# The sample tile's products as pairs of 64 stationary columns, and its memory numerators from queries laid out per batch

**Trace summary.** The page is one execution under the profiler, slowest core; times in us unless marked ns, Lnnn a source line. Parts: engine busy times, 40 slices in busy tenths (PEclk is TensorE's granted clock), DMA queues, the critical chain, the costliest instruction groups (busy, mean ns, idle before and its releaser), DMA issues.

```text
span 2773.4 us, 19814 instructions
## 1 busy us (share of the span) xinstructions
PE 1595.0 (58%) x6033; PEld 904.8 (33%) x6033; DVE 1943.4 (70%) x2692; ACT 279.3 (10%) x622; POOL 1105.8 (40%) x644
## 2 busy tenths in 40 slices
PE   7997998768997756976676666455495000000000
PEld 3454662223444425655555555111132000000000
DVE  0123187765786575687777778786657999999998
ACT  0021120000111000111111111000010000000000
POOL 0000003222444142134333334123315888888885
PEclk9999999999998778988888888667798555555555
DMA  8986779998999799999999998879977999999997
GB/s 260 323 271 229 272 267 388 414 414 330 351 405 354 292 372 401 320 372 391 391 400 384 375 402 348 272 288 331 402 272 319 422 422 422 422 422 422 422 422 307
DMA packets 263310, 990.95 MB, mean 357 GB/s; under 512 B 31273, under 2 KB 56558, under 8 KB 179392
## 3 DMA queue, kind: packets, MB, share of 16 engines
q0 software_dynamic: 92160, 671.13, 59.6%
q1 hardware_dynamic: 165904, 317.29, 32.6%
q10 hardware_dynamic: 5168, 1.60, 0.2%
HBM read 978.63 MB, written 19.77 MB: 360 GB/s over the span
## 4 chain that ended last, share of the span: by engine, by line
PE 38%; DMA 21%; POOL 18%; DVE 11%; issue 5%; SPq 5%; ACT 1%; DVEq 0%; POOLq 0%
POOL arena L1880 18%; PE ps L789 15%; DMA arena<-in_peer_v_dram,arena 6%; DMA arena<-in_w_in_dram 6%; DMA arena<-in_cache_nsa_kv_dram 5%; PE ps L859 4%; PE ps L390 3%; DVE arena L1328 3%; PE ps L1025 2%; SPq L595 2%; PE ps L747 2%; PE ps L393 2%; SPq L596 2%; PE ps L1001 1%; PE ps L421 1%
## 5 line engine op out<-in xcount | busy, mean ns | idle before, releaser
L1880 POOL DMA_INDIRECT arena<-in_peer_u_dram,arena x320 | 512.1, 1600 | 1074.7 <-DVE arena L1325 634.0
L1325 DVE CUSTOM_DVE_ANT_0 arena<-arena 128x2048 bf16<-128x2048 f32 x320 | 733.3, 2292 | 171.3 <-DMA arena<-in_peer_u_dram,arena 167.0
L1880 POOL DMA_INDIRECT arena<-in_peer_v_dram,arena x320 | 593.5, 1855 | 562.9 <-DVE arena L1328 196.8
L1328 DVE SCALAR_TENSOR_TENSOR arena<-arena 128x2048 f32<-128x2048 f32 x260 | 611.3, 2351 | 90.0 <-DMA arena<-in_peer_v_dram,arena 52.0
L789 PE MATMUL ps<-arena 128*128 128x512 f32 (+3 forms) x1248 | 554.6, 598 | 72.9 <-DMA arena<-in_w_in_dram 53.9
L789 PEld LDWEIGHTS ps<-arena 128*128 128x128 f32 (+1 forms) x1248 | 210.6, 184 | 387.3 <-issue 364.2
L859 PE MATMUL ps<-arena 128*128 128x512 f32 (+1 forms) x384 | 196.8, 668 | 24.6 <-DMA arena<-in_w_out_dram 24.2
L747 PE MATMUL ps<-arena 128*128 128x512 f32 x288 | 135.3, 622 | 52.1 <-DMA arena<-in_peer_v_dram,arena 50.4
L390 PE MATMUL ps<-arena 128*128 128x128 f32 x512 | 76.5, 324 | 95.0 <-DMA arena<-in_cache_nsa_kv_dram 95.0
L1025 PEld LDWEIGHTS ps<-arena 128*128 128x128 f32 x1024 | 117.2, 193 | 3.8 <-issue 3.8
L1025 PE MATMUL ps<-arena 128*128 128x128 f32 x1024 | 117.6, 276 | 0.0
(11 more groups left out here) (338 smaller groups left out, 1563.9 us busy)
## 6 DMA issues: line engine op xcount, KB each, us to landing
arena<-in_w_in_dram SPq DMA_DIRECT2D x96, 1024.0 KB, 7.5
arena<-in_w_out_dram SPq DMA_DIRECT2D x48, 1024.0 KB, 7.0
arena<-in_peer_wq_dram SPq DMA_DIRECT2D x48, 1024.0 KB, 6.0
arena<-in_cache_nsa_kv_dram SPq DMA_DIRECT2D x128, 384.0 KB, 8.5
arena<-in_cache_nsa_kv_dram SPq DMA_DIRECT2D x128, 128.0 KB
arena<-in_state_win_kv_dram SPq DMA_DIRECT2D x32, 256.0 KB, 21.8
out_s_win_dram<-in_state_win_kv_dram SPq DMA_DIRECT2D x8, 1008.0 KB, 8.0
arena<-in_peer_u_dram,arena POOLq DMA_INDIRECT x320, 10.2
```

The lines of the kernel that those rows point to most:

```text
L1325: nc.vector.tensor_tensor_reduce(out=PROD, in0=rows_in, in1=H[t], scale=1.0, scalar=0.0, op0=ALU.mult, op1=ALU.add, accum_out=DOTS[:, c:c ...
L1328: nc.vector.scalar_tensor_tensor(out=ACC[t], in0=rows_in, scalar=GG[:, t, c:c + 1], in1=ACC[t], op0=ALU.mult, op1=ALU.add).then_inc(g_used, 1)
L1880: nc.gpsimd.indirect_dma_start(BUF[SLOT[p]], None, tables[kind], bass.IndirectOffsetOnAxis(EIDX[:, t, c:c + 1].bitcast(U32), 0)).then_inc( ...
```

**Old kernel.**

| | before |
|---|---|
| median of 3 runs | 2774.0 us (2772.99 to 2776.54) |
| the profiled execution | 2775.33 us |
| its span | 2773.4 us |
| mean granted TensorE clock | 0.786 of full speed |
| PE busy | 1595.0 us (58%) |
| PE weight load busy | 904.8 us (33%) |
| DVE (vector) busy | 1943.4 us (70%) |
| ACT (scalar) busy | 279.3 us (10%) |
| POOL (GpSimd) busy | 1105.8 us (40%) |
| moved by DMA | 990.95 MB, mean 357 GB/s |

**Computes.**

```python
def hybrid_layer(x, ...):
    z = rmsnorm(x, norm1_g) @ w_in                      # (rows, 6200)
    ...
    q = nq.reshape(B, S, NSA_KV_HEADS, NSA_GROUP, HEAD_DIM)
    o_cmp, o_sel, o_win, nsa_rows, win_state = nsa_fn(q, kv)   # scores q.k per kv head
    ...
    # mLSTM, per batch b and head h: C is the carried memory (128 x 128)
    num = a[..., None] * jnp.einsum('bhtd,bhde->bhte', qq, C) + jnp.einsum('bhts,bhse->bhte', wqk, vv)
    ...
    x = x + jnp.concatenate([y_a, y_b, y_c], axis=-1) @ w_out
    x = x + peer(rmsnorm(x, norm2_g), pwq, psub, pu, pv)

def peer_block(x, wq, subkeys, u, v):
    q = (x @ wq).reshape(T, PEER_HEADS, 2, PEER_DKEY // 2)
    s = jnp.einsum('thcd,hcnd->thcn', q, subkeys)
    ...                                                 # top 16 of each half, top 16 of their sums
    act = jax.nn.gelu(jnp.einsum('td,thkd->thk', x, u[eidx]))
    return jnp.einsum('thk,thkd->td', g * act, v[eidx])
```

**Change tried.** Three kinds of products with 64 stationary columns are split in two. In the projection and in the query projection of tile 2, the 512 moving columns are taken as two halves of 256: one product writes them to rows 0 to 63 of the result bank, the other to rows 64 to 127. In the attention's scores the two head pairs, which were summed in one result from zero-padded queries, each write their own 64 rows. The 64 sample rows of `x` are held twice, on both row halves, so that the scaling on eviction has its factors on both.

In the mLSTM of tile 2 the queries of each head are laid out per batch, with zeros in the other batches' columns. Eight products accumulate over the batches into one 64x128 result, where two products of 512 columns gave all batches' results for all rows, which were then masked and summed on the vector engine. Loads of tile 2 are also put in another order: the state vectors and the rows of the attention branches are asked for earlier, three of the memory loads later.

```diff
+HC = WC // 2
...
-        VB, QCM = (mem3(R_Z + ZC + 1024 * n, DEC_B, DH) for n in (1, 2))
+        VB = mem3(R_Z + ZC + 1024, DEC_B, DH)
+
+        QM = [mem3(R_Z + ZC + 2048 + 512 * (h % 2), DEC_B, 64) for h in range(MH)]
+        QM_OWN = [mem3(R_Z + ZC + 2048 + 512 * (h % 2), DEC_B, 72)[:, :, 0:8] for h in range(MH)]
...
+                half = [slice(64 * hp, 64 * hp + 64) for hp in range(2)]
                 for hp in range(2):
-                    last = nc.tensor.matmul(ps[:, 6, :], QB[:, hp], KTG[:, hp], start=(hp == 0), stop=(hp == 1))
+                    last = nc.tensor.matmul(ps[half[hp], 6, :], QB[:, hp, half[hp]], KTG[:, hp], start=True, stop=True)
...
-                    nc.tensor.matmul(ps[:, 7, 0:128], QB[:, hp], CK[:, hp], start=(hp == 0), stop=(hp == 1))
+                    nc.tensor.matmul(ps[half[hp], 7, 0:128], QB[:, hp, half[hp]], CK[:, hp], start=True, stop=True)
...
-                        last = nc.tensor.matmul(ps[:, g, :], QB[:, hp], (PTB, KTG)[g % 2][:, hp], start=(hp == 0), stop=(hp == 1))
+                        last = nc.tensor.matmul(ps[half[hp], g, :], QB[:, hp, half[hp]], (PTB, KTG)[g % 2][:, hp], start=True, stop=True)
...
-                        sp.dma_start(XS[rows(2)], x_rows[2]).then_inc(ld_xs, 16)
+                        for x in range(2):
+                            sp.dma_start(XS[64 * x:64 * x + 64], x_rows[2]).then_inc(ld_xs, 16)
...
                     sp.wait_ge(t_pv, 7 * DEC_B + 7)
+                    sp.dma_start(N32[0:32], state_mlstm_n[0].rearrange("b h d -> (b h) d")).then_inc(ld_m, 16)
+                    sp.dma_start(M0B[0:8], state_mlstm_m[0]).then_inc(ld_m, 16)
+                    branches(DEC_B - 1)
                     for h in range(3):
                         sp.dma_start(MC[h], state_mlstm_C[0].rearrange("b h d e -> h d b e")[h]).then_inc(ld_mc, 16)
-                    branches(DEC_B - 1)
-                    sp.dma_start(N32[0:32], state_mlstm_n[0].rearrange("b h d -> (b h) d")).then_inc(ld_m, 16)
-                    sp.dma_start(M0B[0:8], state_mlstm_m[0]).then_inc(ld_m, 16)
...
+                if t == 2:
+
+                    sp.wait_ge(st_or, 48 * DEC_B + 48)
+                    for n in range(3):
+                        sp.dma_start(OS[n][0:64], branch_out[n].rearrange("b q h d -> (b q) (h d)")).then_inc(ld_os, 16)
                 out_weights(0, 12 if t < 2 else 4)
...
                 if t == 2:
-
-                    sp.wait_ge(st_or, 48 * DEC_B + 48)
-                    for n in range(3):
-                        sp.dma_start(OS[n][0:64], branch_out[n].rearrange("b q h d -> (b q) (h d)")).then_inc(ld_os, 16)
...
-                        for bank, lhs, m in zip(banks, (XT, XTS), (P, 64)[:t + 1]):
-                            for k in range(KS * s, KS * s + KS) if i < NFULL else range(KT):
-                                w, n = (RING[:, s, k - KS * s, :], WC) if i < NFULL else (TAILW[:, k, :], TAIL)
-                                last = nc.tensor.matmul(ps[0:m, bank, 0:n], lhs[:, k, 0:m], w, start=(k == 0), stop=(k == KT - 1))
+                        for k in range(KS * s, KS * s + KS) if i < NFULL else range(KT):
+                            w, n = (RING[:, s, k - KS * s, :], WC) if i < NFULL else (TAILW[:, k, :], TAIL)
+                            last = nc.tensor.matmul(ps[:, banks[0], 0:n], XT[:, k, :], w, start=(k == 0), stop=(k == KT - 1))
+                        if t and i < NFULL:
+
+                            for k in range(KS * s, KS * s + KS):
+                                for x in range(2):
+                                    last = nc.tensor.matmul(ps[64 * x:64 * x + 64, banks[1], 0:HC], XTS[:, k, :],
+                                                            RING[:, s, k - KS * s, HC * x:HC * x + HC], start=(k == 0), stop=(k == KT - 1))
+                        elif t:
+                            for k in range(KT):
+                                last = nc.tensor.matmul(ps[0:64, banks[1], 0:TAIL], XTS[:, k, :], TAILW[:, k, :], start=(k == 0), stop=(k == KT - 1))
...
-                        for j in range(2):
-                            last = nc.tensor.matmul(ps[0:64, m_memory + j, :], MQT[:, h, 0:64], MC[h][:, 4 * j:4 * j + 4], start=True, stop=True)
+                        pe.wait_ge(v_qm, h + 1)
+                        for b in range(DEC_B):
+                            last = nc.tensor.matmul(ps[0:64, m_memory, 0:DH], QM[h][:, b], MC[h][:, b], start=(b == 0), stop=(b == DEC_B - 1))
...
                             for k in range(KS):
-                                last = nc.tensor.matmul(ps[0:64, 4 + c % 2, :], XT[:, KS * s + k, 0:64], RING[:, s, k, :],
-                                                        start=(s == 0 and k == 0), stop=(s == 3 and k == KS - 1))
+                                for x in range(2):
+                                    last = nc.tensor.matmul(ps[64 * x:64 * x + 64, 4 + c % 2, 0:HC], XT[:, KS * s + k, 0:64],
+                                                            RING[:, s, k, HC * x:HC * x + HC], start=(s == 0 and k == 0), stop=(s == 3 and k == KS - 1))
...
-                        nc.scalar.activation(STAGE[rows(2), 0:w], ps[rows(2), banks[1], 0:w], ACT.Copy, scale=rstd[rows(2), N1[2]]
-                                             ).then_inc(a_zs, 1)
+                        both, n = (slice(0, P), HC) if i < NFULL else (rows(2), w)
+                        nc.scalar.activation(STAGE[both, 0:n], ps[both, banks[1], 0:n], ACT.Copy, scale=rstd[both, N1[2]]).then_inc(a_zs, 1)
                         act.wait_ge(a_zs, i + 5)
-                        act.dma_start(z_rows[:, o:o + w], STAGE[rows(2), 0:w]).then_inc(st_z, 16)
+                        for x in range(2 if i < NFULL else 1):
+                            act.dma_start(z_rows[:, o + n * x:o + n * x + n], STAGE[64 * x:64 * x + 64, 0:n]).then_inc(st_z, 16)
...
-                        nc.scalar.copy(QTOK[0:64, c % 2], ps[0:64, 4 + c % 2, :]).then_inc(a_q2, 1)
+                        nc.scalar.copy(QTOK[0:64, c % 2, 0:HC], ps[0:64, 4 + c % 2, 0:HC])
+                        nc.scalar.copy(QTOK[0:64, c % 2, HC:WC], ps[64:P, 4 + c % 2, 0:HC]).then_inc(a_q2, 1)
...
                 if t == 2:
+
+                    own(nc.vector.memset(mem(R_Z + ZC + 2048, 512 * 2), 0.0))
+                    dve.wait_ge(a_mt, 6)
+                    for h in range(2):
+                        nc.vector.tensor_copy(QM_OWN[h], MQT[:, h, 0:64].rearrange("p (b q) -> p b q", q=8)).then_inc(v_qm, 1)
...
-                        own(nc.vector.tensor_tensor(QCM[r], ps[r, m_memory:m_memory + 2, :].rearrange("p j (b e) -> p (j b) e", e=DH),
-                                                    bc(bm[r].unsqueeze(2), [m, DEC_B, DH]), ALU.mult))
-                        own(nc.vector.reduce_sum(HN[r], QCM[r].rearrange("p b e -> p e b"), AX))
-                        own(nc.vector.scalar_tensor_tensor(out=HN[r], in0=HN[r], scalar=EX[r, 1:2], in1=m_num[r, 0:P], op0=ALU.mult, op1=ALU.add))
+                        if h < 2:
+                            nc.vector.tensor_copy(QM_OWN[h + 2], MQT[:, h + 2, 0:64].rearrange("p (b q) -> p b q", q=8)).then_inc(v_qm, 1)
+                        own(nc.vector.tensor_scalar(HN[r], ps[r, m_memory, 0:DH], EX[r, 1:2], None, ALU.mult))
+                        own(nc.vector.tensor_tensor(HN[r], HN[r], m_num[r, 0:P], ALU.add))
```

More of the change, by code:

```diff
@@ L321, in hybrid_step @@
             sem("decay_spread"), sem("weighted_keys_ready"), sem("memory_update_done"), sem("memory_ready"), sem("memory_stored"))
+        v_qm = sem("masked_queries_ready")
         t_no, v_no, a_sig, v_ssq, a_ssq, ld_g = sem("n_transposed"), sem("n_ready"), sem("out_gate_exp"), sem("head_ss_ready"), sem("head_rms_ready"), sem("mlstm_g_in")
@@ L579, in _ @@
                     sp.wait_ge(st_out, 16 * 7)
-                    sp.wait_ge(st_z, 16 * 13)
+                    sp.wait_ge(st_z, 32 * NFULL + 16)
                     sp.dma_start(Z[2][r], z_rows).then_inc(ld_z, 16)
@@ L761, in _ @@
                     if t:
-                        pe.wait_ge(ld_xs, 16)
+                        pe.wait_ge(ld_xs, 32)
                         transposed(2, XS, t_x, 4)
@@ L1049, in first_square @@
             def first_square(u):
-                act.wait_ge(ld_x, 16 * u + 16) if u < 2 else act.wait_ge(ld_xs, 16)
+                act.wait_ge(ld_x, 16 * u + 16) if u < 2 else act.wait_ge(ld_xs, 32)
                 if u:
                     act.wait_ge(a_own, u + 1)
-                nc.scalar.activation(XSQ[rows(u)], (X, X, XS)[u][rows(u)], ACT.Square, accum_out=ss[rows(u), N1[u]]).then_inc(a_own, 1)
+                nc.scalar.activation(XSQ, (X, X, XS)[u], ACT.Square, accum_out=ss[:, N1[u]]).then_inc(a_own, 1)
             def first_root(u):
                 act.wait_ge(v_rstd1, R1[u])
-                nc.scalar.activation(rstd[rows(u), N1[u]], ss[rows(u), N1[u]], ACT.Sqrt).then_inc(a_own, 1)
```

(16 more changed lines are left out.)

**After the run.** Run time went down by 1.6%.

| | before | changed |
|---|---|---|
| median (lowest to highest) | 2773.49 us (2762.88 to 2776.54, 4 runs) | 2725.24 us (2720.7 to 2732.35, 4 runs) |
| ratio to before | 1 | 0.984, 95% interval 0.9812 to 0.9869 |
| span of the profiled execution | 2773.4 us | 2718.9 us |
| mean granted TensorE clock | 0.786 | 0.764 |
| PE busy | 1595.0 us | 1487.3 us |

The kernel became 48.3 us faster by the medians (their quotient is 0.983); a time of 2726 us had been forecast. The interval of the ratio leaves 36 to 52 us. The two profiled executions differ by 54.5 us, mostly because the changed kernel's was the fastest of its four, 4.5 us under their median.

The account below looks back on a forecast made before the run. It took PE's work on the sample tile's 64 rows as costly, with DMA limiting projection and attention and vector-engine work limiting memory and routing. 14 + 4 + 2 + 18 + 14 = 52 us gave about 2722; allowing 4 us, 2726 (2700 to 2758).

Parts of the forecast that it names:

- the pairs overlap: Products with 64 stationary columns: two on different halves of the output rows overlap, so 3.58 us becomes about 1.8 us.
- the projection would give far less than PE is spared: Second tile's projection: 39 us of PE spared, but DMA at 412 GB/s needs 156 of 170 us: 14 us, plus 4.
- the attention over the pages gives about 2 us: Attention over the pages, at DMA share 1.00: its shorter score products bring about 2 us.
- the numerators give 11 us: Memory stage: masked product and reduction leave the vector engine for four heads, less 0.4 us for add and copies: 11 us.
- the order of loads gives 8 us: Memory stage: attention rows asked for ahead of the weights give 6 us, state vectors asked for earlier 2 us.
- the query projection gives 14 us: Last tile's query projection: about 11 parts save 1.8 us each, 20 us; routing has its own work, so 14 us.
- 4 us would be lost in the gathers of the end: End of the kernel: 4 us allowed for gains that run into its saturated gathers.
- The strongest way to slower: Pairs do not overlap, doubled weight loads stretch 48 + 16 parts by about 1 us each: about 2792 us; slower 0.04.

**Why the prediction was right, and where its terms were off.**

The kernel became 48.3 us faster, 2725.24 us against the forecast 2726. The main cause is that two products with 64 stationary columns run at once when they write to different halves of the rows: 16 records of 256 columns took 1.95 us so and 3.67 us with both written to rows 0 to 63. With the pairs of the first projection alone put on one half of the rows the kernel took 2739.48 us (14.2 us more), with those of the query projection alone 2741.52 us (16.3 us more). In the profiled executions the two stretches with these projections fell by 11.7 and 16.2 us, about half of the 54.5 us by which these executions differ. The other half is in the memory stage of the sample tile (24.8 us): with the old numerators the kernel took 2736.54 us (11.3 us more), with the old order of loads 2742.01 us (16.8 us more). The four prices add up to 58.6 us and not to 48.3; they need not agree, as one wait hides behind another.

The steps of the prediction, one by one:

- That the pairs overlap, so that 3.58 us of a weight part become about 1.8: they became 1.95. Right. The Trainium skill, in "TensorE: Matmul & The Clock Gate", section "Measured speedup vs the span model", has a speedup of 2.38 for three column tiles of 32 columns. The traces here agree in kind, with 1.88 (3.67 to 1.95 us) for two tiles of 64 in f32.
- That the projection would give far less than PE is spared, 14 us for the 39 us in the part that PE had filled and 4 us more at the projection's start, because DMA fills up: that part went from 170 to 158 us, with the DMA share from 0.97 to 1.01. Over the whole stage PE's busy time fell by 50.6 us (424.8 to 374.2) and the time from its first product to the store behind it from 491.2 to 473.7 us, by 17.5. Right, and sized well. What was left out is that the stage starts later: its first product came 32.3 us after the issue of the sample rows' load, which the change makes twice, and 26.5 us before the change. The scalar engine squares these rows when they land, and the next piece of the queries waits behind that, so PE stood for 5.61 us. With one load the start was 2.7 us earlier, and the kernel took 2718.62 us, which is not clear of the changed kernel's time. The other 3 us are open: the single load landed 16.2 us after its issue there and 12.4 us before the change. Net, the stretch gave 11.7 us where 18 were forecast.
- That the attention over the pages gives about 2 us, as it is DMA-bound: the loop was 2.7 us shorter in the profiled execution, but it varied from 475.8 to 483.0 us among six kernels with the same loop, so no gain can be told from none, and no run puts the score products alone back. PE's saving is seen as waiting: its products waited 95.0 us for pages before and 113.8 us after.
- That the numerators give 11 us, by a masked product and a reduction less for each head on the vector engine: 11.3. Right; from head to head it was 19.0 us with the old numerators and 16.2 us with the new.
- That the order of loads gives 8 us, 6 for the attention rows and 2 for the state vectors: it was worth 16.8 us by the kernel, 17.9 us by the stage. This term was mis-sized. I took the wait for the attention rows as it stood before the change, 6.94 us. But the cheaper numerators bring the vector engine to that wait sooner, and with the old order it is 14.30 us. So the old wait was not the value of the earlier load, but less than half of it. The wait for the state vectors is 3.73 us with the old order, where 2 had been counted. In all, the stage gave 24.8 us where 18 were forecast.
- That the query projection gives 14 us of the 20 that PE saves: 16.2 us in the profiled execution. Right; the routing waited 31.3 us for scores before and 13.4 us after.
- That 4 us would be lost in the gathers of the end, which keep DMA full: nothing was lost. From the end of routing to the end of the kernel it was 668.2 us before, 667.6 after, and 667.6 to 668.4 in every variant. The end takes the same time whenever it starts, so what is gained ahead of it arrives in full.

The close hit is thus partly luck. In the profiled executions memory stage and end came out 11 us better than forecast and the query projection 2 us better, and the first projection, by its late start, 6 us worse. What these errors leave is about the 6.2 us by which the profiled executions differ more than the medians. The interval of the measured gain, 36 to 52 us, is also far wider than the distance to the forecast.

The strongest way to slower, that the pairs do not overlap and twice as many weight loads stretch each weight part by about 1 us, did not occur. Even with both results on rows 0 to 63 the 16 narrow records took 3.67 us, where 8 wide ones had taken 3.58.

**What to carry to other kernels.**

A product with 64 stationary columns that streams 512 columns can be split into two that write to the two halves of the rows. Here that took the products of a weight part from 3.58 to 1.95 us. What the kernel gains must be read from the slack of the next limit: here 20 us of a stage for 52 us of PE, and 16 us for a routing that waited for scores. A small load that the critical engine waits for belongs ahead of large ones in its queue, and its worth is the wait that would stand there after the other parts of the change (14.30 us here), not the wait of before (6.94 us). If the end of a kernel takes the same time whenever it starts (667.6 to 668.4 us here), a gain ahead of it is kept in full.

**What the runs showed of the hardware.**

Two products with 64 stationary columns each, writing to rows 0 to 63 and 64 to 127, run at once: 16 records took 1.95 us so, and 3.67 us when both wrote to rows 0 to 63. The granted clock was 1.00 in both stretches.

The profile gives one record of the pair the same duration in both arrangements, a median of 379 ns, whether the two overlap or follow one another; only the length of a run of records (1.95 or 3.67 us for 16) tells the overlap.

The mean granted clock fell where PE got slack: in the projection's stage it was 0.94 before, 0.94 with the pairs on one half, and 0.85 with the overlap. The mean is made of two levels, 2.4 GHz (1.0) and 1.2 GHz (0.5); where PE was busy only 18.10 of 49 us, from 1803 to 1852 us of the changed kernel, it was 0.50 throughout. Just ahead of the projection the price of the lower level shows: eight records of the same products (L997) took 1.06 us at a granted clock of 1.00, at 379.37 us of the changed kernel, and 2.08 us at 0.50, at 386.03 us, after PE had waited 5.61 us for the scalar engine. What the lower clock costs in the projection itself, which waits for DMA with the overlap, no run here separates.

Loads of 256 KB landed 19.0 us after their issue (median of three) behind four loads of 1 MB in the same queue, and 5.4 us after it when they were issued ahead of them.
